# Rotary key and forget gate tiles: high and low weights in one stationary operand

**Profile.** One profiled execution on the slowest core, in us unless ns is written; L12 is line 12 of the kernel. 1 busy time (PEld: TensorE's weight loads), 2 busy tenths in 40 slices (PEclk: granted clock), 3 DMA queues, 4 the chain that ended last, 5 costly groups with the idle time before them and its releaser, 6 DMA issues.

```text
span 2525.8 us, 31567 instructions
## 1 busy us (share of the span) xinstructions
PE 2423.5 (96%) x11542; PEld 1975.4 (78%) x11542; DVE 1262.4 (50%) x1789; ACT 890.6 (35%) x1344; POOL 396.3 (16%) x391
## 2 busy tenths in 40 slices
PE   4999999999999999999999998799999999999997
PEld 2778888788888778888788886688877888887886
DVE  8655543366446555543366546525245444444333
ACT  4422222365223422223365224322224444444221
POOL 6400000033003300000042003003002122222000
PEclk8999999999999999999999999999999999999998
DMA  3355554212322455554212222322321222222331
GB/s 139 134 178 172 170 183 140 83 56 63 99 91 67 154 171 171 182 175 133 75 59 69 94 88 100 117 93 99 99 90 61 77 81 75 75 82 90 135 100 75
DMA packets 78280, 277.69 MB, mean 110 GB/s; under 512 B 8832, under 2 KB 9088, under 8 KB 77824
## 3 DMA queue, kind: packets, MB, share of 16 engines
q1 hardware_dynamic: 61344, 213.29, 25.8%
q0 software_dynamic: 16864, 63.45, 7.4%
HBM read 268.31 MB, written 8.39 MB: 110 GB/s over the span
## 4 chain that ended last, share of the span: by engine, by line
PE 80%; issue 9%; DVE 6%; POOL 3%; ACT 2%; DMA 0%; DVEq 0%; ACTq 0%; SPq 0%; POOLq 0%
PE bank L308 25%; PE bank L310 25%; PE bank L309 25%; POOL sum L393 1%; DVE w_lo L303 1%; ACT w_hi L293 1%; PE bank L1853 1%; DVE x_lo L1012 1%; POOL probs L380 1%; PE bank L1783 1%; PE bank L1917 0%; DVE x_res L1559 0%; DVE squares L1018 0%; PE bank L1918 0%; POOL rope_sum L416 0%
## 5 line engine op out<-in xcount | busy, mean ns | idle before, releaser
L310 PE MATMUL bank<-x_hi,w_hi 128*128 128x512 f32 x2928 | 1146.3, 391 | 0.0
L309 PE MATMUL bank<-x_hi,w_lo 128*128 128x512 f32 x2928 | 1145.2, 391 | 0.0
L308 PE MATMUL bank<-x_lo,w_hi 128*128 128x512 f32 (+1 forms) x2416 | 968.3, 401 | 45.5 <-DVE x_lo L1012 18.3
L303 DVE TENSOR_TENSOR w_lo<-w_raw,w_hi 128x1024 fp32r<-128x1024 f32 x390 | 493.9, 1269 | 826.8 <-ACT w_hi L293 825.4
L293 ACT ACTIVATE w_hi<-w_raw 128x1024 fp32r<-128x1024 f32 x390 | 407.5, 1048 | 986.0 <-PE bank L310 970.3
L310 PEld LDWEIGHTS bank<-x_hi,w_hi 128*128 128x128 f32 x2928 | 549.4, 188 | 120.9
L309 PEld LDWEIGHTS bank<-x_hi,w_lo 128*128 128x128 f32 x2928 | 550.7, 188 | 113.5 <-issue 2.4
L308 PEld LDWEIGHTS bank<-x_lo,w_hi 128*128 128x128 f32 (+1 forms) x2416 | 454.8, 188 | 145.9 <-issue 35.9
L308 PE MATMUL bank<-mix_lo,w_hi 128*128 128x512 f32 x640 | 252.1, 394 | 1.3 <-issue 1.0
L380 POOL TENSOR_SCALAR probs<-probs,stats 128x128 f32<-128x128 f32 (+3 forms) x128 | 138.7, 1089 | 677.4 <-DVE stats L1296 677.3
L308 PEld LDWEIGHTS bank<-mix_lo,w_hi 128*128 128x128 f32 x640 | 120.3, 188 | 26.8 <-issue 1.7
(11 more groups left out here) (296 smaller groups left out, 2191.2 us busy)
## 6 DMA issues: line engine op xcount, KB each, us to landing
w_raw<-stream SPq DMA_DIRECT2D x390, 512.0 KB, 3.4
ada_w<-wada POOLq DMA_DIRECT2D x96, 512.0 KB, 4.6
x_res<-xT SPq DMA_DIRECT2D x16, 256.0 KB, 5.4
x_res_spill<-x_res POOLq DMA_DIRECT2D x8, 512.0 KB, 7.4
x_res<-x_res_spill POOLq DMA_DIRECT2D x8, 512.0 KB, 7.1
outT<-x_res SPq DMA_DIRECT2D x16, 256.0 KB, 2.3
cond_b<-cond POOLq DMA_DIRECT2D x2, 1024.0 KB, 5.3
row_params<-rows POOLq DMA_DIRECT2D x1, 1536.0 KB, 7.4
```

Source lines behind the costliest of these rows:

```text
L303: nc.vector.tensor_tensor(out=WL[:, slot, :cols[n]], in0=RAW[:, slot, :cols[n]], in1=WH[:, slot, :cols[n]].bitcast(F32), op=ALU.subtract). ...
L308: nc.tensor.matmul(out, wh, xl, start=first, stop=False)
L309: nc.tensor.matmul(out, wl, xh, start=False, stop=False)
L310: return nc.tensor.matmul(out, wh, xh, start=False, stop=last)
```

**Timings so far.**

| what | before |
|---|---|
| time, median of 3 runs (lowest to highest) | 2529.3 us (2528.15 to 2529.69) |
| the profiled execution: its own time, its span | 2527.39 us, 2525.8 us |
| PE (TensorE matmul) busy | 2423.5 us, 96% of the span, 11542 matmuls |
| DVE (VectorE) busy | 1262.4 us, 50% |
| ACT (ScalarE) busy | 890.6 us, 35% |
| chain that ended last, by engine | PE 80%, issue 9%, DVE 6%, POOL 3%, ACT 2%, DMA 0% |

**Computes.**

```python
# hybrid layers (two of them): 64 columns of proj are k_rope
proj = x @ w_in
(q_lat, kv_lat, k_rope, g_mla, p_in, g_pool, c_h, c_b, c_c, g_conv) = jnp.split(proj, split_idx, axis=-1)
q = rmsnorm(q_lat, q_norm_g) @ w_uq          # q_lat: 512 columns
k_rope = apply_rope(k_rope, cos, sin)
...
# third layer: 16 columns of z are f_b, one for each head
z = h @ w_in[l]
u_a, v_a, g_a, q_b, k_b, v_b, g_b, f_b = jnp.split(z, pts, axis=-1)
log_f = jax.nn.log_sigmoid(f_logit + b_f)
F = jnp.cumsum(log_f, axis=1)                # enters the logits as F[t] - F[s]
```

**Patch.** The packed weights of a narrow tile hold its columns twice, side by side, in each block. ScalarE rounds both copies; VectorE then overwrites the second copy with the remainder, in place. One stationary operand so carries high and low weights, and each block takes two matmuls (with the low input, with the high input) that write twice the rows: 128 for the rotary key, 64 for the forget gate. VectorE then adds the two halves of the result: for the rotary key a copy of the upper half out of PSUM and an addition in PSUM ahead of the rotation, for the forget gate a copy and a fused bias and addition in place of the bias alone.

```diff
+        def narrow(l, s):
+            if not isinstance(s, int):
+                return None
+            return {(B2, T2_F): 2 * B2_HEADS}.get((l, s), ROPE if l < B2 and s == T_KR else None)
...
                 dve.wait_ge(w_hi, before + 1)
+                wide = narrow(l, s)
+                if wide:
+                    raw, both = (t[:, slot, :].rearrange("p (k c) -> p k c", c=P)[:, :, wide:2 * wide]
+                                 for t in (RAW, WH))
+                    nc.vector.tensor_tensor(out=both, in0=raw, in1=both.bitcast(F32), op=ALU.subtract)\
+                        .then_inc(w_lo, 1)
+                    continue
...
                 dve.wait_ge(S["lat_dg"], 8 * (l + 1))
+                V.tensor_copy(LAT[0:ROPE, 6, :], PS[7][ROPE:P, :]).then_inc(S["kr_sum"], 1)
+                dve.wait_ge(S["kr_sum"], 2 * l + 1)
+                TT(out=PS[7][0:ROPE, :], in0=PS[7][0:ROPE, :], in1=LAT[0:ROPE, 6, :], op=ALU.add)                    .then_inc(S["kr_sum"], 1)
+                dve.wait_ge(S["kr_sum"], 2 * l + 2)
                 a, b = rope(PS[7], S["rope_k"], 4 * l)
...
-            TS(fx, PS[6][0:32, :], EXT[0:32, E_BF:E_BF + 1], None, ALU.add).then_inc(S["f_step"], 1)
+            V.tensor_copy(fe, PS[6][32:64, :]).then_inc(S["f_low"], 1)
+            dve.wait_ge(S["f_low"], 1)
+            STT(out=fx, in0=PS[6][0:32, :], scalar=EXT[0:32, E_BF:E_BF + 1], in1=fe, op0=ALU.add, op1=ALU.add)                .then_inc(S["f_step"], 1)
...
-                    last = products(PS[bank][:rows, :], WH[:, slot, col0:col0 + rows], WL[:, slot, col0:col0 + rows],
-                                    xh, xl, n == 0, n == KT - 1)
+                    wide = narrow(l, s)
+                    if wide:
+                        both = WH[:, slot, col0:col0 + 2 * wide]
+                        nc.tensor.matmul(PS[bank][:2 * wide, :], both, xl, start=n == 0, stop=False)
+                        last = nc.tensor.matmul(PS[bank][:2 * wide, :], both, xh, start=False, stop=n == KT - 1)
+                    else:
+                        last = products(PS[bank][:, :], WH[:, slot, col0:col0 + P], WL[:, slot, col0:col0 + P],
+                                        xh, xl, n == 0, n == KT - 1)
...
     t[:, :, :cols] = w[:, c0:c0 + cols].reshape(KT, P, cols)[list(order or range(KT))].transpose(1, 0, 2)
+    if 2 * cols <= P:
+        t[:, :, cols:2 * cols] = t[:, :, :cols]
```

More of the change, by code:

```diff
@@ L209, in build @@
                  "tables q_mm rope_mm rope_cos rope_sw rope_sum qr_hi qr_lo k_mm kn_hi kn_lo v_out v_tr v_hi v_lo qn_hi qn_lo "
-                 "rope_k krh krl "
+                 "kr_sum rope_k krh krl "
                  "s_mm s_nb s_exp s_rc p_norm p_tr pt_hi pt_lo pv_mm pv_out "
@@ L216, in build @@
                  "in2_ev ga_ev va_tr va_ev bn_set sg_sd sg_mul sg_v sg_mm sg_tmp sg_out "
-                 "f_step f_act f2_hi f2_set q2_hi q2_lo k2_hi k2_lo kg_set y_out y_in y_first out2_ev fin").split()
+                 "f_low f_step f_act f2_hi f2_set q2_hi q2_lo k2_hi k2_lo kg_set y_out y_in y_first out2_ev fin").split()
         S = {n: sem(n) for n in names}
@@ L1624, in out_firsts, with tile @@
                             work()
-            def tile(l, s, bank, ready=None, order=range(KT), rows=P, mid={}, i=0, source=None):
+            def tile(l, s, bank, ready=None, order=range(KT), mid={}, i=0, source=None):
                 for n, k in enumerate(order):
@@ L1666, in in_tile @@
                         pe.wait_ge(S["in_ev"], taken(l, m - 2) + 2 * i)
-                    tile(l, m, m % 2 if m != T_KR else 7, rows=P if m != T_KR else ROPE, mid=mid, i=i)
+                    tile(l, m, m % 2 if m != T_KR else 7, mid=mid, i=i)
                 def pool_mm(j):
@@ L1949, in _ @@
                     tile(B2, s, s % 2, i=i)
-            tile(B2, T2_F, 6, rows=2 * B2_HEADS)
+            tile(B2, T2_F, 6)
             def do(f, *x):
```

**Predicted.** The prediction took TensorE to bound the kernel where the change acts. Savings of 3.8 us in the rotary key tiles and 3.0 us at the forget gate sum to 6.8 us, giving 2522.5 us, between 2519.3 and 2525.2 us.

**Outcome.** New time over old: 0.9984, so close to no change.

The changed kernel takes 2524.51 us (median of 20 runs, 2520.47 to 2529.04), beside 2528.19 us for the kernel before (20 runs, 2526.23 to 2530.23): a ratio of 0.9984, 95% interval 0.9978 to 0.9990, so 2.5 to 5.6 us faster. Its runs spread over 8.6 us, those of the kernel before over 4.0 us.

What follows compares the result with a forecast made beforehand.

Steps and rivals of the forecast that it cites:

- A narrow tile falls from 11.03 to about 7.26 us on TensorE: Rotary key tile in two layers, forget gate tile once: 48 matmuls become 32, 3.77 us less each, 11.3 us on TensorE.
- The first half of the rotary key tile's saving: At the sums of squares, mid-tile: TensorE comes 1.88 us earlier and waits 1.88 us for VectorE's last addition, in both layers.
- The second half's saving: Rotary key tile after the sums of squares: 1.88 us a layer stays, 3.8 us in all, despite two added VectorE steps.
- The gate keeps 3.0 us: After the forget gate tile: VectorE's chain starts 3.77 us earlier, has one more step of about 0.73 us; 3.0 us stay.
- The strongest way to slower: Savings end in VectorE waits; added steps cost 1.4 us per layer, 0.7 us at the gate: 2532.8 us; slower given 0.04.

**Why the prediction came out as it did.**

The forecast was 2522.5 us, 6.8 us below the kernel before, between 2519.3 and 2525.2 us. Measured were 2524.51 us (3.7 us below) in one set of 20 runs and 2522.21 us (5.7 us below) in another of 8. The forecast gave most weight, 0.77, to faster by over 0.2%; the ratio of the 20 runs, 0.9984 (0.9978 to 0.9990), is a little inside 0.2%. That the time came within 2.0 us, where the saving fell 3.1 us short, is in part luck: the forecast started from 2529.3 us, the median of three runs, and 20 runs gave 2528.19 us. The main cause of the measured outcome: three tiles lose a third of their matmuls, 11 us of TensorE, but in the two rotary key tiles TensorE comes to the sums of squares 1.74 us too early and waits for VectorE, and behind the gate it waits 0.9 us longer; 6.5 us are left in the trace. What the 20 runs lack of these 6.5 us goes with TensorE's granted clock (a median of 2522.2 us at a mean clock of 0.984, of 2526.2 us at 0.981), for which the forecast had no term. In the set of 8 runs, at a mean clock of 0.984 on both sides, the changed kernel is 5.8 us below the kernel before. With the sums placed four blocks later that wait is gone and the kernel takes 2519.02 us, 3.2 us less than the changed kernel beside it; the same move in the kernel without the change does nothing (ratio 1.0000, interval 0.9991 to 1.0009).

- **A narrow tile falls from 11.03 to about 7.26 us on TensorE.** Right. The gate tile went from 11.12 to 7.37 us. With the sums moved, the rotary key tile went from 12.00 us (with the sums in it) to 8.36 us, 3.64 us less.
- **The first half of the rotary key tile's saving is lost in a wait of 1.88 us, since VectorE's last addition does not move.** Right: 1.74 us in both layers, and in layer 0 the sums start 0.24 us later than they did, though TensorE was ready 1.74 us before.
- **The second half's saving stays, 1.88 us a layer, and the two added VectorE steps behind it lie in slack.** Right in the profiled execution of 2522.18 us: 10.19 us a tile against 12.00 us, 1.8 us less, and no new wait behind the added steps of 0.69 us. This is the step that failed in another execution: the wait was priced at its own length only, and the clock behind it put at full without a reason. In a profiled execution of 2528.32 us the granted clock was 0.50 right behind the same 1.74 us wait, TensorE's level of 1.2 GHz, and matmuls started every 0.43 us for some 6 us. The tile then took 13.38 us, 1.4 us more than before the change, and in the other layer 13.37 us: a loss of 2.8 us where 3.8 us of gain were forecast. The two falls cost 6.4 us; without them this execution would stand at 2521.9 us, beside 2522.05 us, the median of the seven other runs of its set. How many executions pay this is not settled, nor is it shown that the wait causes the fall: of three profiled executions with the wait one has it, of the five others none. With throwaway matmuls in the wait no run of 11 reached 2526 us, where 6 of 28 of the changed kernel do, but the median, 2523.47 us, was not lower.
- **The gate keeps 3.0 us: the chain starts 3.77 us earlier and has one step of 0.73 us more.** Right in the trace: the copy takes 0.68 us, the wait behind the chain grows from 3.3 to 4.2 us, and the tile's 3.75 us less that 0.9 us leave 2.9 us. From the gate tile's first matmul to the product that waits it is 27.8 us in all five profiles with the gate's part and 30.7 us in the three without it. With the gate's part alone the runs show less, 0.4 us by the median (interval of the ratio 0.9984 to 1.0002); its profile falls back by some 1.5 us ahead of the gate tile, from 1258 to 1270 us, where the granted clock was 0.72 and in the profile of before 0.86. What the part is worth in a median stays open.
- **The strongest way to slower: the added VectorE steps on the path.** It did not happen; no wait of TensorE ends on them in the rotary key tiles.

By the profiled execution without the falls in the rotary key tiles, the terms sum to 1.8 + 1.8 + 2.9 = 6.5 us, and the span fell by 5.3 us. The stretches that the change does not touch make the difference. The largest are two: about 1.2 us at the boundary before the third layer, where the granted clock was 0.57 from 1544 to 1548 us and the profile of before has 1.00 at the matching place, and about 1.3 us close to 2330 us, where it was 0.50 from 2328 to 2332 us and before has 0.74 at the matching place; other stretches give 1.3 us back. At the first of these boundaries all six other profiled executions, that of the kernel without the change but with the sums moved among them, show such a fall, so the profile of before is the one without it.

The Trainium skill, TensorE: Matmul & The Clock Gate, Part 1 (The HAM clock gate), states two levels, 1.2 and 2.4 GHz, and that the number of matmuls which one kernel runs at the lower level at its start varies from run to run. The two traces of the changed kernel show a variation of this kind in the middle of a stream: one wait of 1.74 us, once with 0.50 behind it and once with 1.00. The Trainium skill, Trainium Kernel Development and Optimization, Performance Expectations, calls matmul busy time a bad metric because matmuls are pipelined; here PE reads as busy for 4.00 of 4.00 us with 13 matmuls in the window and with 22, though what sets these two apart is the clock.

**What to carry to other kernels.**

When a stream is shortened, look inside it for the points that wait for another engine: what is saved ahead of such a point comes back as a wait unless the point moves along, and here moving one line was worth 3.2 us. A new wait in a dense matmul stream can cost more than its own length: behind a wait of 1.74 us the clock fell in one of three profiled executions, at 3.2 us a tile. Compare two profiles of a kernel whose runs spread before explaining its median, and read a small part's worth from its own stretch of the trace (2.9 us for the gate, the same in five profiles), not from medians that differ with the clock elsewhere.

**What the runs showed of the hardware that was not expected.**

A wait of 1.74 us in a stream that was otherwise dense was followed in one profiled execution by half the granted clock for some 6 us, and in another of the same kernel by the full clock; the rotary key tile took 13.38 us with the fall and 10.19 us without it. The mean granted clock of a run, from 0.980 to 0.986, goes with its time: in the changed kernel's 20 runs the median is 2522.2 us at 0.984 and 2526.2 us at 0.981. A stationary operand of 64 columns did not run faster than one of 128: matmuls of 512 tokens started every 0.230 us with 64 columns and every 0.227 us with 128.
